# Leaving out the unread filler products of a two-block transformer kernel

### What does this kernel compute?

```python
for i in range(DEPTH):                       # 2 layers
    h = mlstm_mixer(...) if i == 0 else gla_mixer(...)
    x = layer_norm(ALPHA * x + h, ...)
    y = ec_moe(x, ...)                       # 16 experts, each picks 32 tokens; 12 MB of weights per expert
    x = layer_norm(ALPHA * x + y, ...)
# second block
h = x + attention(rms_norm(x)) @ w_o
h = h + conv_ffn(rms_norm(h), ...)
return rms_norm(h)
```

### What does the change do?

All calls of `keep_busy` are left out, and the function with them. Waits, transfers and all other work stay as they are, in the same order.

```diff
-        def keep_busy(n, bank, left=consts[:, 0:P], right=consts[:, 0:S]):
-            for _ in range(n):
-                mm(bank[:, 0:right.shape[-1]], left, right, start=True, stop=True, skip_group_check=True)
 def transposes(src, use, between=0):
-                if i == 0:
-                    keep_busy(between, PS[3])
 def mlstm():
             pe.wait_ge(zeros_ready, 1)
-            keep_busy(3, PS[4], xT_t[:, 0:P], xT_t[:, 0:S])
             transposes(x_tok, U_X0)
-            keep_busy(3, PS[4], ident, ident)
 def gla():
-            keep_busy(4, PS[0])
             turn_only(x_tok, U_X1, 0)
...
-            keep_busy(5, PS[2])
             block_project(O_GLA, U_Y1, route=U_M1)
 def moe(layer, use):
             logits(1, range(4), 4, 3).then_inc(logits_done, 1)
-            keep_busy(1, PS[3])
...
                 if r:
                     pe.wait_ge(router_steps, rounds_count(layer, r))
-                keep_busy(3, PS[3], right=consts[:, 0:P])
...
-                    if e == E - 1 and c == 2:
-                        keep_busy(4, PS[0])
...
-                    if e == E - 1:
-                        keep_busy(4, PS[3])
 def attention():
-            keep_busy(9, PS[0])
             block_project(QK_LOW, U_ATT)
```

### What does the profiler show before the change?

How to read it: one execution, slowest core, us unless ns; L and a number is a source line. 1 busy time by engine, 2 the same in 40 slices (tenths; PEclk the granted TensorE clock), 3 DMA queues, 4 the chain that set the end, 5 groups by cost and what they waited for, 6 DMA issues and landing times.

```text
span 1505.3 us, 21787 instructions
## 1 busy us (share of the span) xinstructions
PE 1265.8 (84%) x9388; PEld 741.3 (49%) x9388; DVE 514.5 (34%) x984; ACT 246.5 (16%) x502; POOL 315.4 (21%) x274
## 2 busy tenths in 40 slices
PE   8999996668677669999997657677678999999998
PEld 7555543223323234865643223223224975899943
DVE  1686111001001006576311001000002565489894
ACT  1033110000000001361400000001001134212120
POOL 2634000000000005674200000000000654375700
PEclk9999999878878989999999989889779999999999
DMA  9928999999999999844899999999999963835100
GB/s 339 381 106 347 387 428 426 427 428 427 428 427 427 428 424 370 340 162 182 327 428 427 428 428 427 426 428 426 428 427 404 342 216 112 278 115 205 48 0 28
DMA packets 89183, 497.89 MB, mean 331 GB/s; under 512 B 8788, under 2 KB 31776, under 8 KB 65024
## 3 DMA queue, kind: packets, MB, share of 16 engines
q1 hardware_dynamic: 86592, 490.23, 80.3%
q0 software_dynamic: 2496, 6.28, 1.2%
HBM read 495.41 MB, written 1.07 MB: 330 GB/s over the span
## 4 chain that ended last, share of the span: by engine, by line
PE 48%; DMA 40%; DVE 2%; another core or an unknown queue 1%; ACT 1%; issue 1%; SPq 0%; DVEq 0%; ACTq 0%
DMA weight_ring<-in_moe_w_down 34%; PE bank L980 13%; PE bank L983 8%; PE bank L1285 5%; PE bank L1489 4%; PE bank L1359 4%; PE bank L1339 3%; DMA phase_room<-in_moe_w_gate 3%; DMA weight_ring<-in_moe_w_gate 3%; PE bank L942 2%; PE bank L1260 1%; PE bank L1458 1%; PE bank L1205 1%; PE bank L885 1%
## 5 line engine op out<-in xcount | busy, mean ns | idle before, releaser
L1285 PE MATMUL bank<-weight_ring,x_tok 128*32 128x256 f32 x3328 | 226.2, 421 | 106.2 <-DMA weight_ring<-in_moe_w_up 87.9
L1285 PEld LDWEIGHTS bank<-weight_ring,x_tok 128*32 128x32 f32 x3328 | 114.4, 118 | 215.5 <-issue 93.9
L772 POOL TENSOR_TENSOR weight_ring<-weight_ring 128x512 f32<-128x512 f32 x120 | 163.2, 1391 | 183.2 <-PE bank L980 73.6
L1339 PE MATMUL bank<-weight_ring,xT 128*32 128x512 f32 x864 | 135.0, 756 | 67.2 <-DMA weight_ring<-in_moe_w_down 59.2
L761 POOL TENSOR_TENSOR weight_ring<-weight_ring 128x512 f32<-128x512 f32 x60 | 80.1, 1368 | 446.1 <-DMA weight_ring<-in_w_qkv 433.3
L2373 DVE TENSOR_TENSOR xT<-xT,bank 128x256 f32<-128x256 f32 x32 | 13.5, 422 | 461.8 <-PE bank L1285 461.8
L1359 PE MATMUL bank<-x_tok,xT 128*128 128x512 f32 x256 | 124.8, 632 | 0.0
L2380 DVE COPY x_tok<-bank 128x512 f32<-128x512 f32 x32 | 22.1, 692 | 243.7 <-PE bank L1339 243.7
L1339 PEld LDWEIGHTS bank<-weight_ring,xT 128*32 128x32 f32 x864 | 27.2, 123 | 147.6 <-DMA weight_ring<-in_moe_w_down 67.0
L1359 PEld LDWEIGHTS bank<-x_tok,xT 128*128 128x128 f32 x256 | 48.8, 202 | 85.0 <-issue 83.6
L801 POOL DMA_DIRECT2D phase_room<-in_gla_w_in x1 | 1.0, 961 | 424.2 <-PE bank L1339 424.2
(11 more groups left out here) (330 smaller groups left out, 1580.4 us busy)
## 6 DMA issues: line engine op xcount, KB each, us to landing
weight_ring<-in_moe_w_up SPq DMA_DIRECT2D x52, 2048.0 KB, 49.2
weight_ring<-in_moe_w_down SPq DMA_DIRECT2D x52, 2048.0 KB, 49.4
weight_ring<-in_moe_w_gate SPq DMA_DIRECT2D x50, 2048.0 KB, 50.0
phase_room<-in_moe_w_gate SPq DMA_DIRECT2D x12, 2048.0 KB, 42.7
phase_room<-in_moe_w_up SPq DMA_DIRECT2D x12, 2048.0 KB, 49.4
weight_ring<-in_w_up SPq DMA_DIRECT2D x22, 1024.0 KB, 11.1
phase_room<-in_moe_w_down SPq DMA_DIRECT2D x8, 2048.0 KB, 50.2
weight_ring<-in_gla_w_in SPq DMA_DIRECT2D x6, 2048.0 KB, 24.4
```

Source lines behind the costliest of these rows:

```text
L772: nc.gpsimd.tensor_tensor(b, a, b, ALU.subtract).then_inc(weights_summed[x], 1)
L1285: last = mm(bank[q * CAP:(q + 1) * CAP, 0:S], xinT[:, 4 * r + k, j * CAP:(j + 1) * CAP], w[k][:, q * S:(q + 1) * S], start=(r == 0 and k = ...
L1339: last = mm(PS[i][k * CAP:(k + 1) * CAP, :], hidT[:, 4 * r + k, :], w[k][:, i * 512:(i + 1) * 512], start=(r == 0), stop=(r == 1), skip_gr ...
```

### How long did it take before?

| | |
|---|---|
| median of 3 runs | 1509.1 us (1506.71 to 1509.52) |
| profiled execution | 1507.06 us, span 1505.3 us |
| mean granted TensorE clock | 0.927 of full |
| PE busy | 1265.8 us (84%) |
| DVE / ACT / POOL busy | 34% / 16% / 21% |
| transfers | 497.89 MB, mean 331 GB/s |

### Did it help?

Run time stayed within half a per cent, up by 0.40%.

The changed kernel takes 1512.72 us (median of 7 runs, 1512.29 to 1517.95), the kernel before 1506.71 us beside it (7 runs). The ratio is 1.0040, with a 95% interval of 1.0029 to 1.0052: 6.0 us slower, between 4.4 and 7.8. In the three later sets of runs the kernel before has medians of 1508.59, 1508.39 and 1507.93 us, so that 1506.71 is low for it and the true cost may lie nearer the interval's lower end.

The account below looks back on a forecast made before the run. Transfers bound the expert layers; TensorE work ahead of and behind them and the mixers move the end. Losses 6.5 less gains 2.2 gave +4.3 us, placed between 1511.4 and 1513.4 at 1512.9; own range 1510.5 to 1516, overall 1508.3 to 1517.5.

Parts of the forecast that it names:

- Cold gathers: Both routers: without fillers the gathers start at half clock, delaying the first freed row; loss 2.1 us each, 1.4 to 3.0.
- The wait of 4.3 us for the clock: Second router: clock low when fillers began at 727.13, back at 731.4, 4.3 us later; used to size cold stretches.
- the whole expert layer with them: Behind the first router: transfers start later by the 2.1 us loss and the entire expert layer shifts with them.
- Fillers in the way: Fillers running past ready work: gains of 1.36 us at GLA output projection, 0.5 at second router, 0.3 at start.
- Start: Kernel start: first projection may run at half clock; loss 0.7 us, ends 0 and 2.2, against a gain of 0.3.
- the products of zeros: Three fillers at the start: transposes may run cold without them, but the next wait for x means nothing is lost.
- GLA gap: A 1.7 us gap in `gla()` ahead of transposes: costed at nothing, 2 us if the clock falls there.
- Tails: Last experts' down products and sums behind the last landing: 0.5 us loss each, ends 0 and 2.2; two make 1.0.
- Attention: Way into attention: idle TensorE drops the clock, later idle covers most of it; loss 0.6 us, ends 0 and 1.3.
- (1): Rival: the routers' cold starts don't reach the end, both 2.1 terms go; 1507 to 1509.2 us, no slower; chance 0.25.
- (2): Rival: faster by more than 0.2%, fillers delay more real work than starts show, no cold start; 1505.5 us; chance 0.05.
- (3): Rival: last experts' sums and the ways into GLA and attention all run cold; +10.4 us, 1519; chance 0.15.

Follow-up runs that it names:

- router_out: Only the 16 fillers of each router left out of the kernel before, the 56 others kept: +3.0 us (1.2 to 5.0), ratio 1.0020.
- The narrow fillers: Kernel before with the 15 fillers of each router's rounds streaming 16 columns instead of 128, the one behind the logits out: +5.3 us (3.6 to 6.9).
- gla5_out: Only the five fillers ahead of the GLA output projection left out of the kernel before: -0.8 us (-2.6 to 1.1), ratio 0.9995.
- tuned: Kernel before without the start's three products of zeros and the five fillers ahead of the GLA output projection: +0.8 us (-0.9 to 2.3).
- rest_out: Kernel before with the router fillers kept and all others (start, GLA, last experts, attention) left out: +2.4 us (0.6 to 4.4).
- last_out: Only the fillers of the two last experts left out of the kernel before: +1.2 us (-0.5 to 2.7), ratio 1.0008.
- start_att_out: Only the fillers of the start and of attention left out of the kernel before: +4.2 us (2.7 to 5.7), ratio 1.0028.
- more_experts: Kernel before with the last expert's fillers also given to experts 0 to 7 of each layer: +5.7 us (3.6 to 8.0), ratio 1.0038.
- start_out: Only the six filler products of the start left out of the kernel before: +5.0 us (3.2 to 6.8), ratio 1.0033.

### Why was the prediction right, point by point?

- **Time and sign.** 1512.9 was forecast, 1512.72 measured. The forecast change was +4.3, just below the interval of the measured +6.0 (4.4 to 7.8). It was added to a base of 1508.6, and the kernel before came out at 1506.71 beside the change. A base 1.9 too high and a change 1.7 too small cancel; that the time is right to 0.2 us is luck, the sign is not.
- **Cold gathers.** Forecast 2.1 us at each router. From their begin to the first freed row it was 2.92 and became 4.85 and 4.86: 1.9 each (1.4 in one router of router_out). Leaving out these fillers alone costs 3.0 us (1.2 to 5.0). The wait of 4.3 us for the clock was read a little short: a mean of 0.72 from 731 to 732 puts the return at 731.56, 4.4 us after 727.13. The narrow fillers show that load, not presence, is the cause. Right, and so is "the whole expert layer with them": 419.85 against 419.86 us.
- **Fillers in the way.** At the GLA output projection 1.36 was forecast and 1.37 is in the profile of gla5_out. At the second router 0.5: there, from the small product to the transpose, the change's profile has 739.04 - 733.67 = 5.37, the kernel before 732.77 - 726.99 = 5.78: 0.4. But that holds for this execution of the kernel before, whose clock came back late; in others the same stretch is 5.28, and the first router shows no gain where the prediction saw none. The mean over ten profiles is 0.3 for each router.
- **Start.** This is the term that was mis-sized: 0.7 less a gain of 0.3, so 0.4 net. Profiles have 2.35, the timed run +5.0 (3.2 to 6.8). A price of 0.7 out of 2.2 supposes that the clock comes back as early in about two thirds of the executions. In none of the four profiles without these fillers did the first projection run whole at full clock (15.50 to 16.30 us against 14.05). Nor is the gain of 0.3 there: behind cold transposes the projection begins 2.95 us after their start without the fillers and 3.04 with. And the products of zeros, put at nothing, may be worth something (tuned).
- **GLA gap.** Costed at nothing, with 2 as its end. It was 1.7 in both profiles of kernels without the four fillers there, and in none of the twelve with them. These four fillers were never taken away alone, so their price in timed runs is not measured.
- **Tails.** 0.5 each, 0 to 2.2: the change's profile has 0 and 1.6 (1.54 + 4.88 less 4.80), rest_out's 0 and 1.4, last_out's 0 and 0 behind the landing, which is 1.0 for the two on average; last_out has +1.2 (-0.5 to 2.7) in time. The profiles fit, the time does not tell it from nothing.
- **Attention.** 0.6, 0 to 1.3: 0 in start_att_out; in the change's profile 1.0, the tail's 1.6 taken off 2.6; in rest_out's 0.35. Fits; it was never timed alone.
- **Rivals.** (1), the cold starts absorbed, is refuted by the first expert layer, which starts late and still lasts 419.85 us, and by router_out's +3.0. The dry windows ahead of the freed row alone would not do: more_experts, whose gathers are warm, has one at 0.00 as well (155 to 156 us). (2) needed warm gathers and a faster kernel. (3), cold tails, describes the profiled execution in part: 1517.95.

With what the profiles show put in for each term, the sum is 1.9 + 1.9 + 2.35 + 1.7 + about 1 for tails and attention, less 1.4 and 0.4, so 7.1, inside the interval. The timed parts (+3.0, +5.0, +1.2, -0.8) add up to 8.4 without the GLA gap, each within 2 us; that is no contradiction to 6.0, and no proof of the split. What the runs show is the routers' part, by cause and by time; that the rest of the loss is mostly the start and the GLA gap is argued from profiles.

The Trainium skill (TensorE: Matmul & The Clock Gate, "HAM oscillation — how this bites in real kernels") has the waits between bursts send the next burst to half clock; the gathers' 3.78 against 2.05 us, behind 5.16 us of idle, agree. The Trainium skill (TensorE: Matmul & The Clock Gate, "What's actually happening") gives the two levels as 1.2 and 2.4 GHz; the clock column has them as 0.50 and 1.00, and durations that nearly double agree with their ratio.

### What carries over to other kernels?

A filler is worth its place only where the work behind it is on the path and the engine would otherwise wait: here ahead of the gathers, whose first freed row starts the transfers, and at the kernel's start. The same filler costs its own time where it runs past the releaser (1.4 us at one place, 0.3 us on average in each router). Fillers in experts 0 to 4 cost 5.7 us, since they delay the freeing of buffers on which transfers wait. Look at the clock of the work behind it, not at TensorE's busy share: narrow products kept the engine busy for 6.6 us and left the clock down. And one profile of each kernel is not enough to compare them: look at the same stretch in many.

### What did the runs show that I had not expected?

- The clock column reads 1.00 at the start while the matmuls run slowly: the first eight transposes of the changed kernel take 1.94 us at a recorded 1.00, the same as at 0.50. In start_out, in the midst of the slow first projection, the column reads 1.00 with four instructions in a microsecond, where rows 11 have six at a mean of 0.83:

```profile
11.00:12.00 1.00, 1.00 (x4) 0.82 (x3) 0.00 (x0) 0.00 (x0) 0.00 (x0) 1.00 1.05 408
```

Durations tell the clock there, the column does not.
- Twelve wide instructions in 2.90 us ahead of the gathers, against thirty in 4.91, leave the gathers where no filler at all does (3.72 and 3.78 us).
- The first products behind the mLSTM transposes also ran cold in four profiles (5.27 or 5.37 us for eight instead of 3.67), in the change, start_out, start_att_out and more_experts, with no filler near them in any. So did the second half of the router's logits, products of 16 columns: 2.35 to 3.27 us for 16 instead of 1.96, in 12 of the 28 routers of the 14 profiles, with and without edits ahead of them. The change's first router and the kernel before (L1212 was L1223, L976 was L983):

```profile
113.47 5.37 PE L976 MATMUL bank<-weight_ring,xT 128*128 128x512 f32 x8 [1.13 <-issue]
144.04 3.26 PE L1212 MATMUL bank<-router,xT 128*128 128x16 f32 x16 [0.25 <-ACT xT L1654]
...
112.27 3.67 PE L983 MATMUL bank<-weight_ring,xT 128*128 128x512 f32 x8 [1.13 <-issue]
141.15 1.96 PE L1223 MATMUL bank<-router,xT 128*128 128x16 f32 x16 [0.25 <-ACT xT L1672]
```

If such stretches of 1.3 to 1.7 us come and go between executions of one kernel, they may make up much of the 5 us over which its runs scatter; one profile for each kernel doesn't show that.
